# Forgetting attention: the output projection in two halves of its contraction

**Trace summary.** The page is one execution under the profiler, slowest core; times in us unless marked ns, Lnnn a source line. Parts: engine busy times, 40 slices in busy tenths (PEclk is TensorE's granted clock), DMA queues, the critical chain, the costliest instruction groups (busy, mean ns, idle before and its releaser), DMA issues.

```text
span 2472.5 us, 41739 instructions
## 1 busy us (share of the span) xinstructions
PE 2340.0 (95%) x16876; PEld 1887.4 (76%) x16876; DVE 1208.6 (49%) x1491; ACT 574.9 (23%) x1168; POOL 1296.2 (52%) x837
## 2 busy tenths in 40 slices
PE   6988989899999999988999999999999998999999
PEld 4765878578888877666788888787877866888887
DVE  8858443475343362566643334518045566633333
ACT  4541333221010122144211101101104451211100
POOL 4652001056666665465566666567554534666665
PEclk9998999999999999999999999999998999999999
DMA  3220000122232222200123222233321101222222
GB/s 143 83 75 22 3 3 3 69 69 94 94 102 93 96 91 77 85 27 27 60 94 102 94 96 99 85 102 101 119 81 49 52 27 60 96 101 94 97 98 85
DMA packets 50446, 188.35 MB, mean 76 GB/s; under 512 B 5616, under 2 KB 5744, under 8 KB 49808
## 3 DMA queue, kind: packets, MB, share of 16 engines
q1 hardware_dynamic: 49824, 183.40, 21.9%
q10 hardware_dynamic: 496, 3.12, 0.4%
HBM read 184.33 MB, written 2.10 MB: 75 GB/s over the span
## 4 chain that ended last, share of the span: by engine, by line
PE 84%; DVE 11%; issue 2%; ACT 2%; POOL 0%; DMA 0%; ACTq 0%; DVEq 0%; SPq 0%; POOLq 0%
PE ps L594 23%; PE ps L596 23%; PE ps L595 23%; PE ps L1074 2%; PE ps L1089 2%; PE ps L606 1%; PE ps L764 1%; PE ps L774 1%; DVE ssq L1702 1%; PE ps L1055 1%; PE ps L772 1%; DVE HL L1907 1%; PE ps L1056 1%; PE ps L755 1%; PE ps L682 1%
## 5 line engine op out<-in xcount | busy, mean ns | idle before, releaser
L439 POOL TENSOR_TENSOR wlo<-raw,whi 128x1024 fp32r<-128x1024 f32 (+1 forms) x353 | 831.1, 2354 | 26.6
L432 POOL TENSOR_SCALAR whi<-raw 128x1024 fp32r<-128x1024 f32 x336 | 363.3, 1081 | 807.7 <-PE ps L596 783.1
L594 PE MATMUL ps<-HH,whi 128*128 128x512 f32 x1312 | 528.5, 403 | 5.7 <-DVE HL L1907 5.7
L596 PE MATMUL ps<-HH,wlo 128*128 128x512 f32 x1312 | 514.6, 392 | 0.0
L595 PE MATMUL ps<-HL,whi 128*128 128x512 f32 x1312 | 514.4, 392 | 0.0
L594 PEld LDWEIGHTS ps<-HH,whi 128*128 128x128 f32 x1312 | 248.0, 189 | 66.8 <-DVE HL L1907 10.3
L594 PE MATMUL ps<-hidH,whi 128*128 128x512 f32 x768 | 298.8, 389 | 0.0
L595 PE MATMUL ps<-hidL,whi 128*128 128x512 f32 x768 | 298.8, 389 | 0.0
L596 PE MATMUL ps<-hidH,wlo 128*128 128x512 f32 x768 | 298.8, 389 | 0.0
L595 PEld LDWEIGHTS ps<-HL,whi 128*128 128x128 f32 x1312 | 248.5, 189 | 52.9 <-issue 4.4
L596 PEld LDWEIGHTS ps<-HH,wlo 128*128 128x128 f32 x1312 | 248.3, 189 | 52.8
(11 more groups left out here) (437 smaller groups left out, 3610.0 us busy)
## 6 DMA issues: line engine op xcount, KB each, us to landing
raw<-stream SPq DMA_DIRECT2D x336, 512.0 KB, 3.2
X<-xT SPq DMA_DIRECT2D x2, 1024.0 KB, 6.5
X<-xT SPq DMA_DIRECT2D x1, 2048.0 KB, 7.8
CW<-cmpw ACTq DMA_DIRECT2D x1, 2048.0 KB, 9.4
out<-X SPq DMA_DIRECT2D x4, 512.0 KB, 2.6
cst<-consts SPq DMA_DIRECT2D x1, 511.5 KB, 9.3
c2f<-consts ACTq DMA_DIRECT2D x1, 466.0 KB, 3.3
c2s<-consts ACTq DMA_DIRECT2D x1, 466.0 KB, 4.5
```

The source lines that it names most:

```text
L432: pool.tensor_scalar(whi[:, s, :, :], raw[:, j, :].rearrange("p (k m) -> p k m", k=DT), 1.0, 0.0, ALU.mult, ALU.add)\
L439: return pool.tensor_tensor(wlo[:, s, a:z, :], raw[:, j, a * P:z * P].rearrange("p (k m) -> p k m", k=z - a), whi[:, s, a:z, :].bitcast(F3 ...
L594: pe.matmul(acc, whi[:, s, k, :], hi, start=start, stop=False)
L596: return pe.matmul(acc, wlo[:, s, k, :], hi, start=False, stop=stop)
```

**Timings so far.**

- median of 3 runs: 2476.59 us (2468.79 to 2479.62)
- the profiled execution: 2474.25 us, span 2472.5 us
- TensorE busy: 2340.0 us, 95%
- VectorE busy: 1208.6 us, 49%
- GpSimd busy: 1296.2 us, 52%
- ScalarE busy: 574.9 us, 23%
- chain that ended last: TensorE 84%, VectorE 11%, issue 2%, ScalarE 2%
- TensorE's granted clock, mean: 0.974

**Reference program.**

```python
def forgetting_attention(q, k, v, c):
    ...
    for s in range(0, T, BLOCK_Q):
        e = s + BLOCK_Q
        logits = jnp.einsum('bhqd,bhkd->bhqk', q[:, :, s:e], k[:, :, :e]).astype(jnp.float32) * scale
        logits = logits + (c[:, :, s:e, None] - c[:, :, None, :e])
        ...
        p = jax.nn.softmax(logits, axis=-1).astype(v.dtype)
        outs.append(jnp.einsum('bhqk,bhkd->bhqd', p, v[:, :, :e]))
    return jnp.concatenate(outs, axis=2)

def fox_layer(h, w_q, q_norm_g, w_o, k_sh, v_sh, c_sh):
    ...
    o = forgetting_attention(q, k_sh, v_sh, c_sh)
    o = jnp.transpose(o, (0, 2, 1, 3)).reshape(B, T, D)
    return o @ w_o

# in the layer loop
        x = x + fox_layer(h, attn_w_q[j], q_norm_g[j], attn_w_o[j], k_sh, v_sh, c_sh)
        x = x + sq_relu_mlp(rmsnorm(x, mlp_norm_g[layer]), mlp_w_in[layer], mlp_w_out[layer])
```

**Patch.** The blocks of `fox_o` are reordered: the first four hold the first half of the contraction (pairs 0 to 3) for all eight output tiles, two tiles in a block, the last four the second half. The first half runs as `fox_half` on bank 7, in pieces of two products behind the transposes of the units from pair 5, unit 1 on (eleven pieces); the twelfth piece and the tiles 6 and 7 (banks 0 and 1) follow behind the last unit. VectorE adds each tile to `X` (`fox_added`), five of them between the units. The second half then runs in blocks of two tiles, and VectorE adds two tiles a block and splits the two of the block before; behind the last block it splits four. GpSimd splits two more weight blocks (pairs 6 and 7) between its units.

```diff
--- before.py
+++ after.py
@@ -344,7 +344,7 @@
             shared[f"na_{what}"] = f"fa_{what}", DT
         for name, first, value in (("fa_k_hi", "z_new", 40), ("fa_k_b", "z", 40), ("fa_k_lo", "q_new", 48), ("fa_rc", "gram_read", 40),
                                    ("fa_q_nat", "kt", 8), ("fa_q_dup", "p2_read", 8), ("fa_pnp", "rt", 8), ("fa_ptd", "t_new", 40),
-                                   ("stack_clear", "bt", 8), ("rb_copy", "rkv_done", 14), ("scan", "h_ready", 8), ("bo_lo", "lo_split", 1), ("level_turn", "lora_up", 15), ("rb_ready", "p2_read", 0), ("p_new_a", "y1_read", 0), ("k2_b", "y1_read", 8), ("na_slope", "u_new_a", 8), ("kc_b", "kk_raw", 16),
+                                   ("stack_clear", "bt", 8), ("rb_copy", "rkv_done", 14), ("scan", "h_ready", 8), ("bo_lo", "lo_split", 1), ("level_turn", "lora_up", 15), ("rb_ready", "p2_read", 0), ("p_new_a", "y1_read", 0), ("k2_b", "y1_read", 8), ("fox_half", "gn_mean", 8), ("fox_added", "gn_c", 8), ("na_slope", "u_new_a", 8), ("kc_b", "kk_raw", 16),
                                    ("na_pos", "bo_row", 1), ("fa_consts", "rec_done", 1),
                                    ("last_tap", "kk_raw", 8), ("gate_mixed", "x_hi", 8), ("gates", "x_lo", 8), ("g_sum", "mixed_weights", 5), ("g_read", "lo_f", 1)):
             shared[name] = first, value
@@ -517,18 +517,17 @@
 
                 b = START["kv_v"] + 4 + p
                 j = b % RAW
-                if b < START["fox_o"] + SPL:
-                    if v == 1:
-                        split_hi(b, j, b // RAW)
-                    elif v == 2:
-                        split_lo(j, 0, DT // 2).then_inc(S("lo_half"), 1)
-                    elif v == 3:
-                        pool.wait_ge(S("lo_half"), p + 1)
-                        split_lo(j, DT // 2, DT).then_inc(S("split_ready"), 1)
+                if v == 1:
+                    split_hi(b, j, b // RAW)
+                elif v == 2:
+                    split_lo(j, 0, DT // 2).then_inc(S("lo_half"), 1)
+                elif v == 3:
+                    pool.wait_ge(S("lo_half"), p + 1)
+                    split_lo(j, DT // 2, DT).then_inc(S("split_ready"), 1)
 
             attend("fa", FOX, AF, lambda p: QR[:, p, :], START["kv_v"] + 4, keys=lambda p: KF[:, p, :], beside=fox_splits)
             GATES = START["gate_y"] + BEFORE_PAIRS - 2
-            splits(START["fox_o"] + SPL, GATES)
+            splits(START["fox_o"] + 4, GATES)
             pool.wait_ge(*count("qk_used", 4))
 
             def nsa_splits(p, v):
@@ -542,7 +541,7 @@
                     elif part == 1:
                         split_lo(j, 0, DT // 2).then_inc(S("lo_half"), 1)
                     else:
-                        pool.wait_ge(S("lo_half"), 7 + n)
+                        pool.wait_ge(S("lo_half"), 9 + n)
                         split_lo(j, DT // 2, DT).then_inc(S("split_ready"), 1)
 
             def first_gate():
@@ -1115,6 +1114,23 @@
                         pe.wait_ge(S("v2_a"), p + 3)
                     for k in range(*STEPS[v]):
                         values_step(p + 3, 7, k)
+                m = DT // 2 * (p - 5) + v - 1
+                if turned and m >= 0:
+                    fox_half(m // 2, 7, 2 * (m % 2), 2 * (m % 2) + 2)
+
+            def fox_half(e, bank, first, end):
+
+                b = START["fox_o"] + e // 2
+                if first == 0:
+                    ready(b)
+                    if 0 < e < 6:
+                        pe.wait_ge(*count("fox_added", e))
+                    pe.wait_ge(S("v2_a"), DT)
+                    pe.wait_ge(*count("fa_out_lo", DT // 2))
+                for k in range(first, end):
+                    mm = three(ps[:, bank, :], (b % SPL, DT // 2 * (e % 2) + k), OH[:, k, :], OL[:, k, :], k == 0, k == DT // 2 - 1)
+                if end == DT // 2:
+                    mm.then_inc(S("blk") if e % 2 else count("fox_half", 0)[0], 1)
 
             def fox_pair(p):
 
@@ -1130,8 +1146,23 @@
             pe.wait_ge(*count("qn2_used", 8))
             attend("fa", FOX, AF, lambda name, p, hp: (KSA[:, p % 2, hp, :], KSB[:, p % 2, hp, :]),
                    lambda name, p, hp, j, w: V2[:, j, (2 * p + hp) * HD:(2 * p + hp + 1) * HD], 2, fox_pair, [6], fox_values)
-            pe.wait_ge(*count("fa_out_lo", DT))
-            linear("fox_o", OH, OL, ("fa_out_lo", 0), ("x_up", 2 * DT), [])
+            fox_half(5, 7, 2, 4)
+            fox_half(6, 0, 0, 4)
+            fox_half(7, 1, 0, 4)
+            for j in range(DT // 2):
+                b = START["fox_o"] + DT // 2 + j
+                ready(b)
+                if j == 1:
+                    pe.wait_ge(*count("fox_added", 6))
+                elif j >= 2:
+                    pe.wait_ge(S("x_up"), 2 * DT + 2 * j - 2)
+                for o in range(2):
+                    for k in range(DT // 2):
+                        if j == 0 and o == 0:
+                            pe.wait_ge(*count("fa_out_lo", DT // 2 + k + 1))
+                        mm = three(ps[:, 4 + 2 * (j % 2) + o, :], (b % SPL, DT // 2 * o + k), OH[:, DT // 2 + k, :], OL[:, DT // 2 + k, :],
+                                   k == 0, k == DT // 2 - 1)
+                mm.then_inc(S("blk"), 1)
             mlp(1, 3, HH, HL)
 
             linear("conv_c", HH, HL, normed_lo("n1"), ("conv_c", 0), [], norm=4)
@@ -2121,9 +2152,30 @@
 
                 if v == 0 and 1 <= p < 6:
                     values_scaled(p + 2, 7)
+                if v % 2 and QT * p + v >= 23:
+                    fox_added((QT * p + v - 23) // 2, 7)
+
+            def fox_added(e, bank):
+
+                if e % 2:
+                    dve.wait_ge(S("blk"), START["fox_o"] + e // 2 + 1)
+                else:
+                    dve.wait_ge(*count("fox_half", e // 2 + 1))
+                mark(dve.tensor_tensor(X[:, e, :], X[:, e, :], ps[:, bank, :], ALU.add), "fox_added")
 
             attend("fa", FOX, AF, lambda p: QR[:, p, :], OH, lambda p: OL[:, p, :], [6], fox_keys=lambda p: KF[:, p, :], beside=fox_values)
-            residual("fox_o", 3, ("mlp_g", 8, HH, HL))
+            fox_added(5, 7)
+            fox_added(6, 0)
+            fox_added(7, 1)
+            dve.wait_ge(*count("fox_added", DT))
+            for j in range(DT // 2):
+                dve.wait_ge(S("blk"), START["fox_o"] + DT // 2 + j + 1)
+                for o in range(2):
+                    e = 2 * j + o
+                    mark(dve.tensor_tensor(X[:, e, :], X[:, e, :], ps[:, 4 + 2 * (j % 2) + o, :], ALU.add), "x_up")
+                for e in ((2 * j - 2, 2 * j - 1) if j else ()) + ((6, 7) if j == 3 else ()):
+                    split_input(e, "mlp_g", 8, HH, HL)
+                    norm_sum(3, e)
             norm_recip(3)
             mlp(1, 3, ("norm1", 0, HH, HL))
             norm_recip(4)
@@ -2238,6 +2290,8 @@
     kmajor = lambda w: w.reshape(DT, P, -1, P).transpose(2, 1, 0, 3).reshape(-1, P, D)
     rows = lambda w: w.reshape(-1, P, D)
 
+    halves = lambda w: w.reshape(2, 4, P, 4, 2, P).transpose(0, 3, 2, 4, 1, 5).reshape(-1, P, D)
+
     def padded(w, rows_, cols):
         return np.pad(w, ((0, rows_ - w.shape[0]), (0, cols - w.shape[1])))
 
@@ -2265,7 +2319,7 @@
         rows(f["rwkv_w_rkv"][0, 1]), rows(f["rwkv_w_rkv"][0, 0]), kmajor(f["rwkv_w_rkv"][0, 2]), rows(g2),
         kmajor(f["rwkv_w_o"][0]), mlp(f["mlp_w_in"][0], f["mlp_w_out"][0]),
         kmajor(f["kv_w"][:, :D]), kmajor(padded(f["kv_w"][:, 2 * D:], D, P)), kmajor(f["attn_w_q"][0]),
-        kmajor(f["kv_w"][:, D:2 * D]), kmajor(f["attn_w_o"][0]), mlp(f["mlp_w_in"][1], f["mlp_w_out"][1]),
+        kmajor(f["kv_w"][:, D:2 * D]), halves(f["attn_w_o"][0]), mlp(f["mlp_w_in"][1], f["mlp_w_out"][1]),
         kmajor(part[9]), kmajor(part[10]), kmajor(part[8]), kmajor(part[12])[:2], kmajor(f["w_branch_b_2"][0]),
         kmajor(part[0][:, heads]), kmajor(np.concatenate([part[i] for i in (3, 5, 1, 2, 4, 6)], 1)),
         kmajor(padded(part[7], D, P)), kmajor(part[12])[2:], kmajor(part[11]), wa, kmajor(f["w_out_2"][0]), mlp(f["w_up_2"][0], f["w_down_2"][0]),
```

**Forecast.** The prediction took TensorE to set the pace, with idle gaps and a clock of 0.88 in the last three pairs. Its terms, -15.0 + 5 - 1.4 + 3 = -8.4 us, took 2476.6 to 2468.2 us, range 2462 to 2474.

**Effect.** Change in run time: -0.39%.

The changed kernel takes 2465.28 us (median of 20 runs) against 2473.94 us for the kernel before (20 runs); the medians lie 8.7 us apart. The ratio, taken from the fast runs alone and so without one run of the kernel before at 3526.67 us, is 0.9961, 95% interval 0.9952 to 0.9970: 0.39% or 9.6 us less. The profiled execution took 2460.95 us, its span is 2459.2 us.

What follows compares the result with a forecast made beforehand.

Steps and rivals of the forecast that it cites:

- Moved work: Last three pairs: 11 pieces of two projection groups, 15.0 us, move from behind the attention into TensorE's idle time; -15.0 us.
- the covered wait: Behind the last pair: the wait for its split output is covered by remaining 6.8 us of first-half work; -1.4 us.
- The price inside the attention: Last three pairs: the added pieces lengthen them by +1.8, +0.2 and +3, the clock paying part; together +5 us.
- the strongest counter-argument: Softmax-to-transposes chain: adds and weight splits stretch each of 11 units by 1.5 us, handover costs 4; about 2481 us; slower 0.03.
- The handover to the MLP: End of the projection: adds and splits in pairs behind a block let 42 matmuls run, not 55, in 13.5 us; +3.0 us.

**Why the prediction was right, and where its terms were off.**

The main cause of the measured 0.39% is that 15.0 us of output-projection matmuls went from behind the attention into the last three pairs of heads and lengthened these by only 4.0 us (40.5 to 44.5). With the new order of the halves kept but all pieces put back behind the attention, the gain was gone: 1.0005 of the time before. The forecast was 8.4 us less. The traces show 8.7 us less from the output copy of the fifth pair of heads to the reciprocal of the MLP's norm, and the timed runs 9.6 us by their ratio (7.4 to 11.9 by the interval), 8.7 by their medians.

**Moved work, -15.0, and the covered wait, -1.4.** Both held. From the output copy of the last pair to the last projection matmul the time fell from 44.8 to 28.3 us, 16.5 less. With the first halves all put back behind the attention, where only the wait is covered, this stretch fell by 1.4.

**The price inside the attention, forecast +5, measured +4.0.** The three pairs were put at +1.8, +0.2 and +3; they came to +1.2, +0.1 and +2.8. The reason given for the first two, that they would go towards the 16.5 us of the earlier, filled pairs, was not borne out. The first came to 15.8 us; the middle one came to 16.4, but with the adds cut it took 15.9, and with the pieces alone 15.8. So its number was luck. For the last pair, 5.4 us of matmuls in its gaps, the reason held: TensorE is now busy for all of its 12.3 us. What pays for the 15.0 us can be read from the windows: 4.0 us are length, 6.5 are idle time of TensorE that vanished (9.91 to 3.45), and the remaining 4.5 are time that the matmuls which stood there before no longer need. TensorE's busy time grew by 10.5 us, from 30.6 to 41.1, and not by 15.0, as the granted clock of the stretch went from 0.87 to 1.00.

The Trainium skill, TensorE: Matmul & The Clock Gate, under What's actually happening, says that "the default state is throttled, and activity releases the throttle". The trace agrees: 0.87 with gaps, 1.00 when they were filled. But filling them does not make it sure. In one more execution with the same pieces, whose only other change lies behind the attention, the clock was 0.53 for 3.4 us of the middle pair, from 1.3 us after a wait of TensorE of 1.43 us, and the three pairs took 46.1 us: a price of 5.6 instead of 4.0. In four other executions with these pieces it stayed at 1.00, at 43.9 to 44.5 us.

Pieces of half the size, added to the kernel before as extra work, show how far this goes: 7.5 us of matmuls left the three pairs at 40.4 us (40.5 without), and full pieces, 7.5 us more, took them to 43.9. Each of the two is one execution. The price was TensorE's own. The full pieces alone, with no adds on VectorE and no additional splits on GpSimd, made 3.4 of the 4.0 us; cutting the adds in the changed kernel took off 0.5. So the strongest counter-argument, each unit stretched by 1.5 us through the adds and splits, missed by far: they cost 0.6 us over all 11 units, not 16.5.

**The handover to the MLP, forecast +3.0, measured +3.8.** This term was taken from a place where the kernel already worked in the new manner, the end of an MLP. The mechanism named was the pairing of tiles: VectorE splits four of them behind the last block. That is half of it, with the fall of the clock that goes along. With the second half signalled and treated tile by tile the handover took 10.2 us, against 12.1 in the changed kernel and 8.3 before. The other 1.9 us the prediction had not seen. In the second half TensorE delivers a tile every 2.72 us and no longer every 5.44, and beside GpSimd's weight splits VectorE needs 3.0 us for one: the sum of squares took 2.88 us there and 0.68 where GpSimd rested. With these splits cut to almost nothing the handover fell to 7.5 us and VectorE waited for TensorE at every tile. Before, at 5.44 us a tile, the same slow operations were hidden behind TensorE's work: VectorE still waited 0.87 us for the next tile.

A part of the 3.8 us is the clock: TensorE was granted 0.86 in the changed kernel's handover. With the five adds inside the attention cut, the same handover ran at 1.00 and still took 11.5 us. So the 3.8 us are some 0.6 for the clock, 1.3 for the pairing (11.5 to 10.2, both at 1.00) and 1.9 for VectorE's slow operations.

The Trainium skill, SBUF — State Buffer, under Who interferes with whom, says that a VectorE instruction with two SBUF inputs contends with a GpSimd instruction that reads SBUF, and that one with at most one SBUF input doesn't, unless it runs in a two-port mode. The trace agrees for the first two kinds: the sum of two SBUF tiles went from 0.68 to 2.88 us, while the residual add, one input of which lies in PSUM, stayed at 0.67 to 0.69 in the same stretch. A copy from SBUF to SBUF, with one input, went from 0.42 to 2.61 us there.

The two misses, 1.0 us too much and 0.8 too little, nearly cancelled; the sum was closer than its parts. Treating the second half tile by tile is worth 1.9 us in the trace, 0.08%; the timed runs (0.9971, 0.9956 to 0.9986, against 0.9961, 0.9952 to 0.9970) don't resolve it.

**What to carry to other kernels.**

Work put into the gaps of a stretch where TensorE idles and its clock dips has a rising price: here the first 7.5 us cost nothing, the second 7.5 us 3.4 (one execution each), and a dip that stayed in one other execution cost 1.6 more. Price it by windows of the stretch, length, busy time and clock, and not by idle time alone. And when a phase is cut so that its results come at twice the pace, check the engine behind it at its durations beside its neighbours (3.0 us for a tile against 2.72), not at its undisturbed ones (2.1).

**What the runs showed of the hardware.**

The clock gave back more than a reading of idle time suggests. The middle of the last three pairs took 16.3 us in the kernel before, at a granted clock of 0.79, and 14.4 us at 1.00 with 2.7 us of matmuls added: more work, 1.9 us less time. Where the dip falls differs between executions of the same code: with the pieces put back behind the attention the first pair had 0.78 and the second 0.89, before it was 0.88 and 0.79, and the three pairs together took 40.3 and 40.5 us. And a wait alone does not tell whether it comes: behind a wait of 1.43 us the clock fell in one execution, and behind one of 1.44 us at the same place it stayed at 1.00 in another.
